# The split activations of an expert stored in the second half of the token tile hT

## The diff under test

`m_hi` and `m_lo` are no tiles of their own any more. They are views of the same 1,024 elements per partition that `y_hi` and `y_lo` name, `hT_hi[:, 4:8]` and `hT_lo[:, 4:8]`, in the same layout `[P, 2, 4, P]`. No instruction and no wait is added or taken away. The two tiles took 4 KB per partition each, and the four tiles opened after them begin 8 KB lower.

```diff
         c_idx = sb("c_idx", [P, TT * 2], U32)
-        m_hi = sb("m_hi", [P, 2, 4, P], F32R)
-        m_lo = sb("m_lo", [P, 2, 4, P], F32R)
         rows_split = ExitStack()
         region[0] = rows_split
         ht_hi = sb("ht_hi", [P, TT, D], F32R)
...
         y_hi = hT_hi[:, 4:8, :].rearrange("p a b -> p (a b)")
         y_lo = hT_lo[:, 4:8, :].rearrange("p a b -> p (a b)")
+        m_hi = y_hi.rearrange("p (c f s) -> p c f s", c=2, f=4)
+        m_lo = y_lo.rearrange("p (c f s) -> p c f s", c=2, f=4)
```

## The program it belongs to

```python
D_MODEL, SEQ, D_FF, N_EXPERTS, TOP_K = 1024, 256, 2816, 8, 2

def swiglu(h, w_gate, w_up, w_down):
    return (jax.nn.silu(h @ w_gate) * (h @ w_up)) @ w_down

def moe_ffn(h, w_router, w_gate, w_up, w_down):
    ...
    top_vals, top_idx = lax.top_k(logits, TOP_K)
    top_w = jax.nn.softmax(top_vals, axis=-1)
    gates = jnp.einsum('nk,nke->ne', top_w, jax.nn.one_hot(top_idx, N_EXPERTS, dtype=jnp.float32))
    out = jnp.zeros_like(hf)
    for e in range(N_EXPERTS):
        out = out + gates[:, e:e + 1].astype(hf.dtype) * swiglu(hf, w_gate[e], w_up[e], w_down[e])
    return out.reshape(B, S, D)
```

## The kernel as it stood

| | |
|---|---|
| time, median of 3 (lowest to highest) | 1277.78 us (1275.0 to 1281.63) |
| profiled execution, its time / its span | 1276.55 us / 1274.7 us |
| granted TensorE clock, mean | 0.981 |
| TensorE matmul busy | 1226.9 us (96%) |
| TensorE weight load busy | 1021.7 us (80%) |
| VectorE busy | 998.9 us (78%) |
| ScalarE busy | 831.1 us (65%) |
| moved from and to HBM | 351.11 MB read, 7.86 MB written |
| chain that ended last | PE 91%, DVE 3%, ACT 2% of the span |

### One profiled run, no edit

How to read it: one execution, slowest core, us unless ns; L and a number is a source line. 1 busy time by engine, 2 the same in 40 slices (tenths; PEclk the granted TensorE clock), 3 DMA queues, 4 the chain that set the end, 5 groups by cost and what they waited for, 6 DMA issues and landing times.

```text
span 1274.7 us, 17491 instructions
## 1 busy us (share of the span) xinstructions
PE 1226.9 (96%) x6222; PEld 1021.7 (80%) x6222; DVE 998.9 (78%) x1156; ACT 831.1 (65%) x919; POOL 85.7 (7%) x71
## 2 busy tenths in 40 slices
PE   6999899999899988999999999999999999999997
PEld 6966788888797677888888888888888888888775
DVE  4885665665668647998888888888888888888996
ACT  5555555445554745777777777777777777777764
POOL 2000000000000002010010000000000000000830
PEclk9989999999999897999999999999999999999998
DMA  9430766555353039999999999999999999999961
GB/s 297 150 132 1 208 226 192 178 189 175 117 180 116 1 125 399 375 368 359 395 366 367 395 361 362 397 368 374 391 359 371 393 363 363 394 362 375 396 229 49
DMA packets 186372, 357.52 MB, mean 280 GB/s; under 512 B 15255, under 2 KB 73173, under 8 KB 186292
## 3 DMA queue, kind: packets, MB, share of 16 engines
q1 hardware_dynamic: 183436, 344.89, 76.0%
q0 software_dynamic: 2688, 11.46, 2.4%
q10 hardware_dynamic: 200, 0.54, 0.1%
HBM read 351.11 MB, written 7.86 MB: 282 GB/s over the span
## 4 chain that ended last, share of the span: by engine, by line
PE 91%; DVE 3%; ACT 2%; issue 1%; DMA 1%; SPq 1%; POOL 0%; POOLq 0%; DVEq 0%; ACTq 0%
PE bank L1607 23%; PE bank L1609 23%; PE bank L1608 23%; PE bank L1883 6%; PE bank L1884 3%; PE bank L1949 1%; DVE lo_ring L1105 1%; PE bank L1699 1%; PE bank L1675 1%; PE bank L1768 1%; PE bank L1696 1%; PE bank L1701 1%; PE bank L1915 1%; PE bank L1930 1%; DVE cv L1211 1%
## 5 line engine op out<-in xcount | busy, mean ns | idle before, releaser
L1105 DVE TENSOR_TENSOR lo_ring<-raw_m,hi_ring 128x2048 fp32r<-128x2048 f32 x168 | 389.5, 2328 | 53.8 <-ACT hi_ring L769 53.0
L769 ACT ACTIVATE hi_ring<-raw_m 128x2048 fp32r<-128x2048 f32 x168 | 322.2, 1918 | 79.9 <-PE bank L1609 79.9
L1607 PE MATMUL bank<-hi_ring,hT 128*128 128x512 f32 (+1 forms) x832 | 318.3, 383 | 2.1 <-DVE lo_ring L1105 1.9
L1609 PE MATMUL bank<-hi_ring,hT 128*128 128x512 f32 (+1 forms) x832 | 311.5, 374 | 0.0
L1608 PE MATMUL bank<-lo_ring,hT 128*128 128x512 f32 (+1 forms) x832 | 310.8, 374 | 0.0
L1105 DVE TENSOR_TENSOR lo_ring<-raw_a,hi_ring 128x2048 fp32r<-128x2048 f32 x96 | 221.9, 2321 | 37.1 <-ACT hi_ring L769 37.0
L769 ACT ACTIVATE hi_ring<-raw_a 128x2048 fp32r<-128x2048 f32 x96 | 183.5, 1919 | 53.8 <-PE bank L1609 53.8
L1607 PEld LDWEIGHTS bank<-hi_ring,hT 128*128 128x128 f32 x832 | 156.9, 189 | 32.3 <-DVE lo_ring L1105 5.5
L1609 PEld LDWEIGHTS bank<-hi_ring,hT 128*128 128x128 f32 x832 | 156.8, 189 | 28.7
L1100 DVE TENSOR_TENSOR lo_ring<-raw_a,hi_ring 128x2048 fp32r<-128x2048 f32 (+1 forms) x55 | 124.2, 2262 | 69.6 <-ACT hi_ring L763 69.6
L1608 PEld LDWEIGHTS bank<-lo_ring,hT 128*128 128x128 f32 x832 | 157.2, 189 | 26.4
(11 more groups left out here) (313 smaller groups left out, 1494.6 us busy)
## 6 DMA issues: line engine op xcount, KB each, us to landing
raw_m<-in_w_down_exp SPq DMA_DIRECT2D x80, 1024.0 KB, 7.6
raw_a<-in_w_up_exp SPq DMA_DIRECT2D x48, 1024.0 KB, 7.3
raw_m<-in_w_gate_exp SPq DMA_DIRECT2D x48, 1024.0 KB, 6.6
raw_a<-in_w_gate_exp SPq DMA_DIRECT2D x40, 1024.0 KB, 7.3
raw_m<-in_w_up_exp SPq DMA_DIRECT2D x40, 1024.0 KB, 8.2
raw_a<-in_w_in SPq DMA_DIRECT2D x12, 1024.0 KB, 7.3
raw_a<-in_w_gate_dense SPq DMA_DIRECT2D x11, 1024.0 KB, 5.4
raw_a<-in_w_up_dense SPq DMA_DIRECT2D x11, 1024.0 KB, 5.4
```

Source lines behind the costliest of these rows:

```text
L769: A(hi_of(NA + j), t, ACT.Copy).then_inc(hi_ready, 1)
L1105: V.tensor_tensor(lo_of(NA + j), expert_slot(i, j)[0], hi_of(NA + j).bitcast(F32), ALU.subtract).then_inc(lo_ready, 1)
L1607: M(o, lh, rh, start=start, stop=False)
L1609: return M(o, ll, rh, start=False, stop=stop)
```

## Measured

The edit hardly moved the run time (-0.49%).

| | before | after |
|---|---|---|
| time, median of 18 (lowest to highest) | 1280.48 us (1275.0 to 1282.79) | 1272.7 us (1269.41 to 1280.14) |
| ratio | | 0.9951, 95% interval 0.9938 to 0.9963 |
| profiled execution, its time / its span | 1276.55 / 1274.7 us | 1277.67 / 1275.9 us |
| granted TensorE clock, mean | 0.981 | 0.974 |

The kernel became faster by half a per cent, 6.3 us by the ratio (1280.48 x 0.0049). The two profiled executions don't show that in their spans. The reason lies ahead of the experts. These are two answers of the windows view for 0 to 520 us, first before, then after; the columns are the window, its length, busy us of PE, PEld, DVE, ACT and POOL with the number of instructions, the granted clock, DMA share and GB/s.

The account below looks back on a forecast made before the run. The prediction took TensorE to bound the expert items. Its terms summed to 0 us, give or take the spread of earlier runs (1275.0 to 1281.63), so it forecast no change: 1278 us, between 1273 and 1283.

Parts of the forecast that it names:

- TensorE sets the pace in the experts: Expert items, from about 515 us to the end: TensorE busy 100.00 of 100 us at clock 1.00, VectorE 87.65, ScalarE 74.72.
- only another length of matmuls or loads, or their waits, could move the end: Expert items: only longer matmuls or weight loads, or their waiting, could move the end; no instruction or wait changes.
- a matmul with weights from hT costs what one with weights from m_hi costs: Expert down matmuls: 398 ns with weights from hT against 397 ns from m_hi, load 188 ns both; no change.
- writes of the parts cost the same: Experts: VectorE 685 ns into hT, 680 ns into m_lo; ScalarE's m_hi copy 594 ns without idle time ahead.
- they are off TensorE's path: Part writes in the experts: even 36 low parts 5 ns sooner each give 0.2 us, off TensorE's path.
- sharing the place with the y parts brings no wait: After the last down matmul: y parts are written once, so sharing their place adds no wait.
- The rival of a collision between writes into one half of hT and loads from the other: Experts: matmuls beside 48 write pairs, about 61 us, stretch by a fifth, giving about 1290 us; chance of slower 0.04.

## Review

### Why the prediction missed the gain

**The main cause.** The change made the kernel faster by 0.49% (1280.48 to 1272.7 us, ratio 0.9951 with an interval of 0.9938 to 0.9963), because the weights that the down matmuls load now begin at the same remainder by 256 bytes, within a partition, as the ring that is streamed meanwhile. Before, `m_hi` and `m_lo` began 160 past a multiple of 256 and the rings 128 past one, and down matmuls of 512 columns started every 233 ns; in hT, which begins 128 past one, they start every 227 ns. The 1,056 down matmuls took 248.1 us before and 242.2 us after, 5.9 us less. TensorE sets the pace in the experts, so this reaches the end: an item of the loop went from 95.19 to 94.40 us, and 0.77 of these 0.79 us are down matmuls. With `m_hi` and `m_lo` left as tiles of their own and only moved by 224 bytes, onto the same remainder, the kernel took 1272.32 us, ratio 0.9949: the whole gain without the change. With both rings alone moved by 32 bytes in the changed kernel, the distance was 233.2 ns and the time 1285.63 us; with the rings and hT moved together it was 227.1 ns and 1274.47 us. So the place of one operand against the other counts, and not that of either in the memory.

**That TensorE sets the pace in the experts** was right: 500.00 of 500 us busy at a clock of 1.00, before and after. So was that only another length of matmuls or loads, or their waits, could move the end: the down matmuls became shorter.

**That a matmul with weights from hT costs what one with weights from m_hi costs** was the step that failed. It was read from the mean length of a matmul, 398 against 397 ns, and of a load, 188 ns for both, and priced at 0 us; the runs showed 6 us. The 188 ns are right. The lengths are those of the high by high matmuls alone, one in three, and their means hide the difference: among the 573 with weights from hT, 51 of over 420 ns, each the first of a piece, raise the mean from 390 to 398 ns. In the low by high and high by low ones, of which none is that long, it was there to be read, 391 and 389 ns from hT against 395 and 395 ns from m_lo and m_hi. And the length of a matmul isn't what the stream costs. Matmuls overlap: one of 0.39 us starts every 0.23 us, and the distances between starts add up to the time. The timeline of the kernel before shows them. Here are gate and up matmuls from hT and then down matmuls from m_hi and m_lo, less than 5 us apart:

```profile
706.21 0.39 PE L1608 MATMUL bank<-lo_ring,hT 128*128 128x512 f32 x1
...
708.48 0.40 PE L1609 MATMUL bank<-hi_ring,hT 128*128 128x512 f32 x1
708.71 0.39 PE L1607 MATMUL bank<-hi_ring,m_hi 128*128 128x512 f32 x1
...
711.04 0.40 PE L1608 MATMUL bank<-lo_ring,m_hi 128*128 128x512 f32 x1
```

The ten distances from 706.21 to 708.48 are 227 ns each, the ten from 708.71 to 711.04 are 233 ns each. 6 ns by 1,056 is 6 us, by which the forecast would have been 1272 us in place of the 1278 us. These rows alone would have made it a suspicion, as the two groups differ in more than the tile of the weights: the down matmuls also change the bank of PSUM that they write every three matmuls, and the gate and up ones don't.

**That writes of the parts cost the same** was right (684 ns for VectorE's into hT, 594 ns for ScalarE's), and so was that they are off TensorE's path. **That sharing the place with the y parts brings no wait** was right as well. TensorE stood idle for 0.7 us ahead of its high by high matmuls from 520 to 1200 us, against 0.6 us before, and that was for the split weight pieces.

**The rival of a collision between writes into one half of hT and loads from the other** didn't come about: the down matmuls followed each other faster, every 227 ns.

**The range** of 1273 to 1283 us ended 0.3 us above the measured 1272.7 us. It had been drawn from the spread of the runs alone, around a sum of zero, and the sum lacked this term of 6 us. That the miss looks so small is luck: the forecast started from a median of three runs before, 1277.78 us, and 18 runs gave 1280.48 us.

The Trainium skill, on the page "TensorE: Matmul & The Clock Gate", section "Step-by-step: what each phase is for", says that TensorE has two independent read ports into SBUF, one for the streamed operand and one for the weights, so that loading the next weights takes no read bandwidth from the matmul that runs. The runs here agree as to the overlap: from 600 to 1100 us the loads were busy for 417.62 us while matmuls were busy for all 500 us. But the distance depends on how the two operands lie against each other, by up to 6 ns. By that rule none of the gaps tried would matter; the measurement decides, though no run here shows whether it is the reading of the operands that takes the 6 ns.

**What stays open.** The runs show the relation, not the mechanism behind it. Offsets of 32, 64, 128 and 224 bytes were slow at 232.6 to 233.4 ns and 0 was fast for the expert matmuls of 512 columns; 16 bytes or less were not tried. Nor is offset 0 the best place everywhere: the dense gate and up matmuls, which load from the ring and stream hT in two blocks of 256 columns and alternate with matmuls of 256, took 349.1 to 350.8 ns a pair at offset 0 and 346.8 ns with hT alone 32 bytes further on. With rings and hT moved together the pair took 350.8 ns, and with the rings alone moved 350.3 ns. So the place of hT in the memory doesn't give the 346.8 ns there, but which relation does, and why, stays open. That the fast places repeat every 256 bytes is shown by two kernels: where `m_hi` as a tile of its own, moved by 224 bytes, lies a multiple of 256 but not of 512 from the rings, and where hT does, with rings and hT moved, the distance is 227 ns.

### What to carry to other kernels

Price a stream of matmuls by the distance between starts. Where only lengths are at hand, compare every form of the group and not one of three, since a few long ones after a wait can cover a difference of 6 ns in a mean. Compare the distance between groups of the same shape: if one group stands wider at the same clock and nothing is waited for, look at the addresses of its two operands, and try the place, since one that was favourable for the experts' matmuls wasn't for the dense gate and up ones. Print where the compiled program puts the tiles; small scratch tiles allocated ahead of a large operand move it, and 224 bytes of gap were worth half a per cent here. When a change only moves tiles, its effect isn't zero for that reason; it is the question which pairs of operands it brings into step.

### What the runs showed of the hardware

- While weights are loaded ahead, the distance between fp32r matmuls of 512 columns at a clock of 1.00 was 227 ns where the loaded and the streamed operand began at the same remainder by 256 bytes, and 232.6 to 233.4 ns at offsets of 32, 64, 128 and 224 bytes. Before and after the change, the median length of a down matmul was 395 ns at 233 and 389 ns at 227 ns.
- The place of both together played no part that shows: with both operands moved by 32 bytes it was 227.1 ns, with the rings alone or hT alone moved 233.2 and 233.3 ns.
- The sequence of distances of the down matmuls repeats within 1 ns from item to item of the loop, before and after the change, and depends on the offset: 235 and 232 in turn before, 236 and 231 at 64 bytes, seven values from 228 to 241 at 128 bytes. The dense down matmuls, whose weights also lie 128 off the rings, run through much the same seven values, 232 ns on the mean; with the rings moved by 32 bytes, and thus 96 off, they took 234 ns. Moving `d_hi` and `d_lo` wasn't tried.
- After a stall, such as the 314 ns between two starts at the beginning of a piece, the first nine or so matmuls of a fast group also stand 224 to 236 ns apart before they settle at 227.
